# Feed-forward turns that wait for each bank at its own first write, with a plain second turn

**Trace summary.** The page is one execution under the profiler, slowest core; times in us unless marked ns, Lnnn a source line. Parts: engine busy times, 40 slices in busy tenths (PEclk is TensorE's granted clock), DMA queues, the critical chain, the costliest instruction groups (busy, mean ns, idle before and its releaser), DMA issues.

```text
span 2520.2 us, 28949 instructions
## 1 busy us (share of the span) xinstructions
PE 2477.1 (98%) x10950; PEld 2040.2 (81%) x10950; DVE 1793.4 (71%) x2280; ACT 1281.1 (51%) x1628; POOL 192.0 (8%) x319
## 2 busy tenths in 40 slices
PE   9999999999999999999999999999899999999998
PEld 7888888888888888888888889888687777777777
DVE  6675665664666666665767857675978888889887
ACT  6454444444455453544446546474645555555554
POOL 0010000000010100000001100010100000000000
PEclk9999999999999999999999999999999999999999
DMA  9677666666687867776678855684766666666664
GB/s 334 205 229 216 206 211 209 210 211 200 217 257 236 244 215 233 226 234 217 221 238 236 249 154 173 214 260 156 238 201 201 211 204 204 217 215 200 203 203 148
DMA packets 263739, 545.32 MB, mean 216 GB/s; under 512 B 14896, under 2 KB 21168, under 8 KB 263216
## 3 DMA queue, kind: packets, MB, share of 16 engines
q1 hardware_dynamic: 242432, 477.39, 58.8%
q0 software_dynamic: 21168, 66.08, 9.3%
HBM read 508.29 MB, written 35.13 MB: 216 GB/s over the span
## 4 chain that ended last, share of the span: by engine, by line
PE 93%; DVE 3%; issue 2%; DMA 1%; ACT 1%; POOL 0%; ACTq 0%; DVEq 0%; SPq 0%
PE job L2212 24%; PE job L2218 24%; PE job L2213 24%; PE group L2638 1%; PE group L2637 1%; PE att L2647 1%; PE group L2647 1%; PE att L2637 1%; PE att L2638 1%; PE job L2589 1%; PE job L2590 1%; PE job L2591 1%; PE att L2589 1%; PE att L2590 1%; PE att L2591 1%
## 5 line engine op out<-in xcount | busy, mean ns | idle before, releaser
L1268 DVE TENSOR_TENSOR lo<-raw,hi 128x1024 fp32r<-128x1024 f32 (+1 forms) x720 | 860.2, 1213 | 487.7 <-ACT hi L721 469.0
L721 ACT ACTIVATE hi<-raw 128x1024 fp32r<-128x1024 f32 (+1 forms) x720 | 751.5, 1053 | 849.5 <-PE job L2218 786.0
L2212 PE MATMUL job<-hi,xh 128*128 128x512 f32 (+1 forms) x1632 | 638.0, 391 | 0.9 <-ACT hi L721 0.6
L2213 PE MATMUL job<-hi,xl 128*128 128x512 f32 (+1 forms) x1632 | 632.3, 388 | 0.0
L2218 PE MATMUL job<-lo,xh 128*128 128x512 f32 (+1 forms) x1632 | 433.9, 388 | 0.0
L2212 PEld LDWEIGHTS job<-hi,xh 128*128 128x128 f32 x1632 | 306.4, 188 | 67.2 <-issue 2.5
L2213 PEld LDWEIGHTS job<-hi,xl 128*128 128x128 f32 x1632 | 306.4, 188 | 63.7 <-issue 1.9
L2218 PEld LDWEIGHTS job<-lo,xh 128*128 128x128 f32 x1632 | 305.4, 188 | 62.6
L2212 PE MATMUL job<-hi,ah 128*128 128x512 f32 x832 | 325.9, 392 | 0.0
L2213 PE MATMUL job<-hi,al 128*128 128x512 f32 x832 | 323.8, 389 | 0.0
L2218 PE MATMUL job<-lo,ah 128*128 128x512 f32 x832 | 222.5, 389 | 0.0
(11 more groups left out here) (409 smaller groups left out, 2666.3 us busy)
## 6 DMA issues: line engine op xcount, KB each, us to landing
raw<-in_ret_w_in SPq DMA_DIRECT2D x94, 1024.0 KB, 5.2
raw<-in_pool_w_in SPq DMA_DIRECT2D x64, 1024.0 KB, 5.5
raw<-in_w_down SPq DMA_DIRECT2D x44, 1024.0 KB, 5.2
raw<-in_w_gate SPq DMA_DIRECT2D x80, 512.0 KB, 3.9
raw<-in_w_up SPq DMA_DIRECT2D x80, 512.0 KB, 4.8
raw<-in_ret_w_out SPq DMA_DIRECT2D x32, 1024.0 KB, 5.3
raw<-in_pool_w_out SPq DMA_DIRECT2D x32, 1024.0 KB, 5.7
raw<-in_w_in SPq DMA_DIRECT2D x28, 1024.0 KB, 6.2
```

Of the source, the lines that this page charges most:

```text
L721: act.activation(hi[:, (U.at * 2 + h) % HS, :, 0:n], src, ACT.Copy).then_inc(hi_ready, 1)
L1268: dve.tensor_tensor(lo[:, (U.at * 2 + h) % LS, :, 0:n], src, hi[:, (U.at * 2 + h) % HS, :, 0:n].bitcast(F32), ALU.subtract).then_inc(lo_re ...
L2212: pe.matmul(o, oh[:, kt, ts], w, start=first and k == 0, stop=False)
L2213: pe.matmul(o, ol[:, kt, ts], w, start=False, stop=False)
```

**Timings so far.**

| what | value |
|---|---|
| median of 3 runs | 2523.0 us (2522.94 to 2524.45) |
| profiled execution | 2522.01 us, span 2520.2 us |
| PE busy | 2477.1 us, 98% of the span |
| DVE busy | 1793.4 us, 71% |
| ACT busy | 1281.1 us, 51% |
| share of PE in the chain that ended last | 93% |
| mean granted TensorE clock | 0.995 of full speed |

**Task.**

```python
hf = rms_norm_2(x, g_ffn[layer])
x = x + (jax.nn.silu(hf @ w_gate[layer]) * (hf @ w_up[layer])) @ w_down[layer]
return rms_norm_2(x, g_final)
```

**Change tried.** Three things are done. First, in a bilinear unit 0, PE waits for the down job J - 2 ahead of BANK1 and for J - 1 only ahead of BANK7; DVE adds the last down job to X in unit 1 after the low part of that unit's first half. Second, three of the four weight sums of unit 0 (one instruction of 128x1024 and one of 128x512) are made by DVE in the last down job of the turn before, ahead of the addition of down job 2. Third, turn 1, the second, is plain: 8 units of 24 matmuls in two jobs, gate then up, and its units carry the sums of tokens (made, split to high and low) that stood in units 5 to 11 of the last output job and turn 0, and in units 0 and 1 of turn 1. The bilinear turns are then 2 to 10, and their counts start there.

```diff
         def ffn_at(i):
-            return Pos(FU - 4 + 12 * i), Pos(FJ - 2 + 4 * i), Pos(TF + i)
+            return Pos(FU - 4 + 12 * i), Pos(FJ + 4 * i), Pos(TF + i)
...
+        PAIRED = 2
...
             for n in range(2, 12):
...
-                if n >= 6:
-                    tokens_high(n - 6)
...
@@ ScalarE @@
+            def second_turn():
+                U, J, I = ffn_at(1)
+                for n in range(12):
+                    split_hi(U + n)
+                    if 1 <= n <= KV:
+                        tokens_high(n - 1)
+                    if n == 5:
+                        wait_drained(act, J - 3)
+                        drain(J - 2, U + 4, lambda t: sg[:, t, :], RS, ACT.Silu)
+                    if n == 6:
+                        hidden_high(I, ah)
...
-                if n >= 6:
-                    tokens_low(n - 6)
-                if n >= 5:
-                    tokens_made(n - 5)
...
+            def plain_hidden(J, U_end):
+                wait_job(dve, U_end)
+                wait_drained(dve, J - 1)
                 for t in range(TT):
+                    ins = dve.scalar_tensor_tensor(fg[:, t, :], pair[J % 2][t][:, :], RS[:, t:t + 1], sg[:, t, :],
                                                    ALU.mult, ALU.mult)
+                ins.then_inc(drained[J % 2], 1)
...
+            def early_sums(U, i, v):
                 n, w = sums_at(i, v), four(U)
...
+                if n:
+                    dve.wait_ge(sums_low, 2 * n)
                 dve.tensor_tensor(wsums[:, 0:2, :], w[:, 0:4:3, :], w[:, 2, :].unsqueeze(1).broadcast_to([P, 2, NB]),
                                   ALU.add).then_inc(sums13_made, 1)
...
+            def start_next(U, i):
+                if i < FC and 0 in BILINEAR:
+                    early_sums(U, i, 0)
+                    sum_two(U, i, 0)
...
@@ VectorE @@
+            def second_turn():
+                U, J, I = ffn_at(1)
+                for n in range(8):
+                    split_lo(U + n)
+                    if n == 1:
+                        plain_hidden(J - 3, U)
+                        wait_drained(dve, J - 3)
+                        hidden_blocks(Pos(TF))
+                    if n == 5:
+                        wait_drained(dve, J - 2)
+                    if n == 6:
+                        hidden_low(I, al, ah)
+                    if n:
+                        tokens_low(n - 1)
+                    tokens_made(n)
+                U = U + KV
+                split_lo(U)
+                tokens_low(7)
+                plain_hidden(J - 1, U)
+                split_lo(U + 1)
+                wait_drained(dve, J - 1)
+                hidden_blocks(I)
+                for j in range(1, 4):
+                    if j > 1:
+                        split_lo(U + j)
+                    if j == 3:
+                        start_next(U + 4, 2)
+                    accumulate(J + j - 1, U + j, j - 1)
...
@@ VectorE @@
             def ffn_turn(i):
...
                         low_of(U + v, 0, slice(0, 2))
+                        if v == 1:
+                            accumulate(J - 1, U, 3)
                         if v - 1 in BILINEAR:
                             low_sums(i, v - 1, 1)
                         low_of(U + v, 1, slice(0, 2))
-                    if v == 0 and i > 1:
-                        accumulate(J - 1, U, 3)
-                    if v == 1:
-                        if i == 1:
-                            first_hidden()
-                        else:
-                            hidden(i - 1)
+                    if v == 1 and i > PAIRED:
+                        hidden(i - 1)
...
                 split_lo(U + 3)
+                start_next(U + 4, i + 1)
                 accumulate(J + 2, U + 3, 2)
...
                 if first:
-                    wait_drained(pe, J - (1 if i == 1 else 2))
-                    wait_drained(pe, J - (2 if i == 1 else 1))
+                    wait_drained(pe, J - 2)
...
+                if first:
+                    wait_drained(pe, J - 1)
                 product(BANK7[:, :], sh[:, s, 0], sl[:, s, 0], wsh[:, 1], wsl[:, 1], first, last).then_inc(sums_used, 1)
...
@@ TensorE @@
+            def second_turn():
+                U, J, I = ffn_at(1)
+                for n in range(8):
+                    unit(U + n, J - 2 + n // 4, xh, xl, 4 * (n % 4), start=n % 4 == 0, stop=n % 4 == 3)
+                U = U + KV
+                pe.wait_ge(t_low, I.value())
+                for j in range(4):
+                    unit(U + j, J + j, ah, al, 0, start=True, stop=True)
```

More of the change, by code:

```diff
@@ L383, in ffn_at @@
         def ffn_at(i):
-            return Pos(FU - 4 + 12 * i), Pos(FJ - 2 + 4 * i), Pos(TF + i)
-        DOWN_U, DOWN_J = FU - 4 + 12 * FC, FJ - 2 + 4 * FC
+            return Pos(FU - 4 + 12 * i), Pos(FJ + 4 * i), Pos(TF + i)
+        DOWN_U, DOWN_J = FU - 4 + 12 * FC, FJ + 4 * FC
         NBIL = len(BILINEAR)
         PLAIN = [v for v in range(KV) if v not in BILINEAR]
+        PAIRED = 2
         E = FJ % 2
@@ L395, in up_count, with nth @@
         def up_count(i, v):
-            return 16 * (2 * (i - 1) + v // 4 + 1)
+            return 16 * (2 * (i - PAIRED) + v // 4 + 1)
+        def nth(i):
+            return i - PAIRED + 1
         def sums_at(i, v):
-            return NBIL * (i - 1) + BILINEAR.index(v)
+            return NBIL * (i - PAIRED) + BILINEAR.index(v)
         def four(U):
@@ L640, in _ @@
                 for v in range(KV):
-                    load_pair(U + v, i, v)
+                    if i < PAIRED:
+                        load(U + v, rows((w_gate, w_up)[v // 4][0], 512 * (v % 4), i * NB))
+                    else:
+                        load_pair(U + v, i, v)
                 for j in range(4):
@@ L1200, in ffn_turn @@
                         high_sums(i, v, 0)
-                    if i == 1 and v < 2:
-                        tokens_high(6 + v)
                     if v == 6:
@@ L1206, in ffn_turn @@
                 split_hi(U)
-                act.wait_ge(first_done, i)
-                if i > 1:
-                    act.wait_ge(gate_made, i - 1)
+                act.wait_ge(first_done, nth(i))
+                if i > PAIRED:
+                    act.wait_ge(gate_made, nth(i) - 1)
                 act.activation(p1s[:, :], BANK1[:, :], ACT.Copy).then_inc(first_copied, 1)
@@ L1214, in ffn_turn @@
                     split_hi(U + 2)
-                act.wait_ge(gate_made, i)
+                act.wait_ge(gate_made, nth(i))
                 for t in range(TT):
@@ L1221, in ffn_turn @@
                 split_hi(U + 3)
-            for i in range(1, FC):
+            second_turn()
+            for i in range(PAIRED, FC):
                 ffn_turn(i)
@@ L1962, in tokens_made @@
             def tokens_made(v):
-                if v < 2:
-                    dve.wait_ge(group_done, OUT4_G + 2)
-                else:
-                    dve.wait_ge(xt_low, X_PARTS[3] + 2 * (v // 2) + 2)
                 ks = slice(2 * v, 2 * v + 2)
@@ L2001, in _ @@
                     x_crossed(3, n // 2 - 2, gain2, G_FFN)
-                if n >= 6:
-                    tokens_low(n - 6)
-                if n >= 5:
-                    tokens_made(n - 5)
             invert(10)
             dve.wait_ge(rms_ready, 10)
-            def first_hidden():
-                wait_job(dve, Pos(FU + 8))
-                wait_drained(dve, Pos(FJ))
+            def plain_hidden(J, U_end):
+                wait_job(dve, U_end)
+                wait_drained(dve, J - 1)
                 for t in range(TT):
-                    ins = dve.scalar_tensor_tensor(fg[:, t, :], pair[(FJ + 1) % 2][t][:, :], RS[:, t:t + 1], sg[:, t, :],
+                    ins = dve.scalar_tensor_tensor(fg[:, t, :], pair[J % 2][t][:, :], RS[:, t:t + 1], sg[:, t, :],
                                                    ALU.mult, ALU.mult)
-                ins.then_inc(drained[(FJ + 1) % 2], 1)
-                wait_drained(dve, Pos(FJ + 1))
-                hidden_blocks(Pos(TF))
+                ins.then_inc(drained[J % 2], 1)
             def hidden(i):
-                dve.wait_ge(gate_ready, i)
-                dve.wait_ge(up_made, i)
+                dve.wait_ge(gate_ready, nth(i))
+                dve.wait_ge(up_made, nth(i))
                 for t in range(TT):
@@ L2061, in low_sums @@
                 dve.tensor_tensor(wsl[:, at, :], wsums[:, at, :], wsh[:, at, :].bitcast(F32), ALU.subtract).then_inc(sums_low, 1)
-            def bilinear_low(U, i, v):
+            def early_sums(U, i, v):
                 n, w = sums_at(i, v), four(U)
@@ L2067, in bilinear_low, with sum_two @@
                 dve.wait_ge(up_landed[U % RAW], up_count(i, v))
+                if n:
+                    dve.wait_ge(sums_low, 2 * n)
                 dve.tensor_tensor(wsums[:, 0:2, :], w[:, 0:4:3, :], w[:, 2, :].unsqueeze(1).broadcast_to([P, 2, NB]),
                                   ALU.add).then_inc(sums13_made, 1)
```

(31 more changed lines are left out.)

**Estimate beforehand.** The prediction took PE to bound the kernel in the feed-forward turns, idle almost only at a turn's first product. Removing 31.8 us of waits and adding 2.7 and 4.5 gave about 25 us net, 2498 us, range 2491 to 2506.

**Outcome.** The kernel now needs 1.4% less time.

The changed kernel takes 2486.9 us (median of 4 runs, 2486.4 to 2487.5) against 2523.4 us before: a ratio of 0.9855 (95% interval 0.9838 to 0.9872), 36.5 us faster. The profiled executions differ by 35.2 us (spans 2520.2 and 2485.0 us). The forecast was 2498 us, with 2491 to 2506 as its range, so the direction was right and the size was not.

What follows compares the result with a forecast made beforehand.

Steps and rivals of the forecast that it cites:

- The start of a turn costs nothing: Starts of nine turns: twelve matmuls (2.72 us) ahead cover DVE's last addition, ending about 0.5 us earlier; waits of 2.4 us vanish.
- DVE comes late to unit 2: Unit 2 of nine turns: DVE comes about 1 us later relative to PE, some 0.5 us new waiting each, 4.5 us.
- The plain turn 1 takes 12 matmuls more and loses its wait: Turn 1: 192 matmuls where it had 180 add 2.7 us; the 9.8 us wait for the hidden block vanishes.
- the waits were priced by their idle time alone: Starts of turns: the listed PE waits, 22.0 us in nine turns and 9.8 us at turn 1, counted as 31.8 us removed.
- The rival that the forecast named: DVE falls behind in every unit; PE waits 3 us or more each turn, 10 in turn 1: about 2532 us; slower 0.02.

**Why the prediction was right about the direction and the waits, and wrong about the size.**

**Main cause.** PE bounds the kernel, and before the change it waited 2.44 us at the start of nine turns for DVE to add the last down job to X (22.0 us) and 9.8 us at the start of turn 1 for the hidden block of turn 0. The change takes both away: 30.2 us of PE's idle time are gone, net of a new wait of 0.29 us in eight turns. With the bank waits, the later addition and the early sums alone the kernel takes 2495.0 us, 27.2 us less than the 2522.2 us of before on that chip; with the plain turn 1 alone 2512.9 us, 9.3 us less. Together they make up the 36.5 us of the whole; by the spans of the profiled executions about 2 us of a shorter turn 1 stand in both.

**The start of a turn costs nothing: right.** It was argued that twelve matmuls (2.7 us) ahead of BANK7, the first bank that needs the last down job read, would cover DVE's last addition once two instructions of weight sums had moved into a pause of 1.88 us. In the trace after, PE passes from the last down job to the turn without idle time, and the addition is over 0.9 us before BANK7 is asked for. Both pieces are needed: with the wait for the last down job put back ahead of the turn's first matmul PE waits 1.84 us nine times (2502.2 us), and with the weight sums made in unit 0 again it waits 0.6 us ahead of BANK7 and more behind it (2502.1 us).

**DVE comes late to unit 2: right, and near in size.** Forecast were 0.5 us in each of nine turns, 4.5 us. The wait stands in eight turns. It is listed with 0.29 us, but such a turn takes 63.6 us where turn 2, without the wait, takes 62.96: 0.66 us each, 5.3 us together, in place of the 4.5. Turn 2 doesn't have it, since DVE has no hidden block to do there.

**The plain turn 1 takes 12 matmuls more and loses its wait: right as far as it went.** 9.8 - 2.7 = 7.1 us were forecast and 9.3 us measured with it alone.

**The step that failed: the waits were priced by their idle time alone.** The sum took the listed 22.0 and 9.8 us as all that the removed waits give back. But behind a wait PE's granted clock sometimes falls from 2.4 to 1.2 GHz. In the kernel before it stood at 0.50 behind four of the nine waits of 2.44 us, and PE made 19 matmuls in 6 us where it made 26 behind the other five; such a turn is 1.6 us longer. That is 4 x 1.6 = 6.4 us. Behind the wait of 9.8 us eight matmuls took 0.42 us each on average and not 0.23: another 1.5 us, and 7.9 us together. Without them the gain would have been about 28.6 us, that is 2494.8 us and inside the forecast range of 2491 to 2506. They were in the trace of before, in the step from matmul to matmul and in the granted clock of short stretches. The page's row of tenths rounds them away (the mean was 0.995) and the view of waits doesn't name them. The mean clock rose to 0.999 with the change. The Trainium skill, "TensorE: Matmul & The Clock Gate", Part 1, gives the engine's clock a throttled level of 1.2 GHz and a full one of 2.4 GHz, set by how busy the engine has been, and says that matmuls of 512 columns start 426.7 ns apart at the lower one. The trace agrees: 0.43 us at a granted clock of 0.50.

**The waits were also a little dearer at full clock, a smaller part of the same step.** A bilinear turn of the kernel before takes 65.65 us where the clock stayed up, and one without any wait (turn 2 of the changed kernel) 62.96 us. So a listed wait of 2.44 us cost 2.7 us, and nine of them 24.2 us and not 22.0. The listed idle time leaves out that matmuls overlap (each lasts 0.39 us, the next starts after 0.23), and the first step behind a wait is 0.31 us.

**The whole account.** The forecast sum was 24.6 us. These terms come to it: 7.9 us of half clock; 2.2 us for the nine waits and 0.2 us, in the same way, for the wait of turn 1; 0.6 us for a small wait of PE in turn 0, for a low part of the tokens, that went when the token sums moved; and 0.4 us because the plain turn 1 takes 65.28 us, 2.3 more than a bilinear one and not 2.7. The new waiting takes 0.8 us more off than forecast. That is 35.1 us, beside 35.2 us between the two spans. The medians differ by 36.5 us, because the profiled execution of the kernel before was 1.4 us under the median of its four runs.

**The rival that the forecast named** was that DVE would fall behind in every unit once it had no rest. It is late at one place of each turn and catches up; the wait stays at 0.29 us from turn 3 to turn 10 and doesn't grow.

What stays open is why the clock fell behind some of nine equal waits and not behind the others. The counts, from one profiled execution of each kernel, are four of nine at 2.44 us in the kernel before and again with the plain turn alone, one of nine at 1.84 us, and none at 0.6 us or less; it also fell behind the one wait of 9.8 us and the one of 4.7 us. They suggest that a shorter wait does it less often, but nine waits are few. Nor do the falls look scattered: with 2.44 us they stand in turns 2, 4, 6 and 9 in one kernel and in turns 2, 4, 6 and 8 in the other. In the other executions of each kernel the mean granted clock agrees within 0.001 with that of the profiled one. So these falls are not the mark of one odd run, though by an estimate from the 3.4 us that such a stretch lasts, 0.001 leaves room for one fall more or less.

**What to carry to other kernels.**

A bank should be waited for at its own first write: if other products can go ahead of it, they run while the bank's reader finishes. But the reader must then be early enough, so work that doesn't depend on the bank is moved into the pause ahead of an earlier wait; neither was enough here without the other. When a wait of TensorE is priced, the stretch behind it is to be read as well as the idle time: the granted clock and the number of matmuls in a few microseconds, wait by wait.

**What the runs showed of the hardware that was not expected.**

- A wait of TensorE of only 2.44 us, in turns that are otherwise all matmuls, was followed by a stretch at half clock in four of nine cases, which cost 1.6 us more, two thirds of the wait's own length. A wait of 1.84 us did so in one of nine cases.
- The half clock doesn't have to begin with the restart: at 2027.80 us four matmuls ran at full step first, and the slow ones came from 2028.79 to 2032.09 us, so that a look at the first matmuls behind the wait misses it. Behind the other short waits that were followed by half clock, two to five matmuls came first.
- Waits cost more than their listed idle time even at full clock: a listed 0.29 us takes 0.45 us from the sequence of matmuls, because a matmul of 0.39 us is usually overlapped by the next one after 0.23 us, and a listed 2.44 us makes a turn 2.7 us longer.
